# Layer 0 adaLN as columns in a two-layer diffusion backbone: modulation in place after the transpose, layer 0 weights in long runs, first x tiles ahead of the adaLN weights

**Trace summary.** The page is one execution under the profiler, slowest core; times in us unless marked ns, Lnnn a source line. Parts: engine busy times, 40 slices in busy tenths (PEclk is TensorE's granted clock), DMA queues, the critical chain, the costliest instruction groups (busy, mean ns, idle before and its releaser), DMA issues.

```text
span 1071.6 us, 20316 instructions; the slowest of 8 cores (1060.9 to 1071.6 us)
## 1 busy us (share of the span) xinstructions
PE 960.6 (90%) x6821; PEld 394.0 (37%) x6821; DVE 593.4 (55%) x1019; ACT 708.9 (66%) x950; POOL 90.9 (8%) x155
## 2 busy tenths in 40 slices
PE   4968988889899998999999997899899999998996
PEld 1333444533233332332444454343343333333333
DVE  3448886754434334433667775363425765565666
ACT  3147764589899998999867775412123768687443
POOL 6022110000000000000011011010100010000112
PEclk9989999999999999999999998999899999999999
DMA  9995653592121120601233437220536350211156
GB/s 176 160 194 98 139 89 51 80 154 59 41 52 43 44 50 1 123 11 40 80 118 119 157 120 157 99 24 6 84 84 147 127 91 2 69 41 60 65 175 233
DMA packets 61362, 98.15 MB, mean 92 GB/s; under 512 B 17703, under 2 KB 40743, under 8 KB 60749
## 3 DMA queue, kind: packets, MB, share of 16 engines
q0 software_dynamic: 37648, 30.08, 20.4%
q1 hardware_dynamic: 23614, 66.77, 19.4%
HBM read 98.28 MB, written 18.91 MB: 109 GB/s over the span
## 4 chain that ended last, share of the span: by engine, by line
PE 65%; ACT 13%; DVE 9%; issue 8%; DMA 4%; another core or an unknown queue 1%; ACTq 0%; DVEq 0%; POOL 0%; POOLq 0%; SPq 0%
PE PS L1775 8%; PE PS L875 6%; ACT ARENA L948 6%; PE PS L1687 5%; PE PS L890 5%; PE PS L1129 4%; PE PS L1112 4%; PE PS L1752 3%; PE PS L902 3%; PE PS L1787 3%; DMA YT<-w_ada 3%; PE PS L1430 3%; PE PS L1807 3%; PE PS L1181 2%; PE PS L919 2%
## 5 line engine op out<-in xcount | busy, mean ns | idle before, releaser
L948 ACT ACTIVATE ARENA<-PS 128x1024 bf16<-128x1024 f32 x292 | 273.9, 1049 | 11.1 <-PE PS L875 9.4
L875 PE MATMUL PS<-ARENA 64*128 64x512 bf16 x576 | 114.0, 388 | 12.1 <-ACT ARENA L948 8.4
L1775 PE MATMUL PS<-HT,W 128*128 128x512 bf16 (+1 forms) x416 | 95.8, 377 | 1.3 <-DVE ARENA L1698 1.2
L890 PE MATMUL PS<-ARENA 128*64 128x512 bf16 x584 | 93.0, 398 | 0.2 <-ACT ARENA L948 0.2
L1869 ACT ACTIVATE ARENA<-PS 128x1024 bf16<-128x1024 f32 (+1 forms) x68 | 65.3, 984 | 33.6 <-PE PS L1787 33.5
L875 PEld LDWEIGHTS PS<-ARENA 64*128 64x128 bf16 x576 | 31.8, 93 | 120.2 <-issue 120.2
L985 DVE TENSOR_SCALAR YT<-PS,VT 128x512 bf16<-128x512 f32 (+1 forms) x20 | 13.9, 696 | 99.7 <-PE PS L919 99.7
L1129 PE MATMUL PS<-ARENA,YT 128*128 128x512 bf16 x288 | 67.4, 388 | 0.2 <-issue 0.2
L1112 PE MATMUL PS<-HT,W 128*128 128x512 bf16 (+1 forms) x320 | 65.0, 358 | 0.0
L1687 PE MATMUL PS<-W,YT 128*128 128x512 bf16 x256 | 57.1, 379 | 4.6 <-DVE YT L1923 4.6
L902 PE MATMUL PS<-ARENA 128*32 128x256 bf16 x1168 | 59.4, 280 | 0.8 <-DVE ARENA L976 0.8
(11 more groups left out here) (234 smaller groups left out, 1654.8 us busy)
## 6 DMA issues: line engine op xcount, KB each, us to landing
YT<-w_ada POOLq DMA_DIRECT2D x12, 1024.0 KB, 11.8
XTB<-x SPq DMA_DIRECT2D x16, 512.0 KB, 4.5
xs<-ARENA SPq DMA_DIRECT2D x16, 512.0 KB, 2.9
ARENA<-xs SPq DMA_DIRECT2D x12, 512.0 KB, 5.0
out<-ARENA SPq DMA_DIRECT2D x12, 512.0 KB, 3.0
ARENA<-ARENA SPq DMA_DIRECT2D x64, 82.7 KB, 2.1
ARENA<-x SPq DMA_DIRECT2D x10, 512.0 KB, 4.4
ARENA<-ARENA SPq DMA_DIRECT2D x64, 65.8 KB, 2.0
```

Source lines behind the costliest of these rows:

```text
L875: m = pe.matmul(to, k, QT[64 * h:64 * (h + 1), p, b * 512:(b + 1) * 512], start=True, stop=True)
L890: pe.matmul(bank(4 + u % 2)[64 * h:64 * (h + 1), :], VA0[:, kt, 128 * h:128 * h + 64], PTs[n % NPT][:, h, :], start=first, stop=last)
L948: act.activation(PTs[n % NPT], PSt[n % 2][:, :].rearrange("p (a n) -> p a n", a=2), AF.Exp, scale=0.125).then_inc(at_e, 1)
L1775: m = pe.matmul(bank(6 + f % 2)[:, 0:tn], Wn[:, k, w0:w0 + 128], HT[:, k, t0:t0 + tn], start=(k == 0), stop=(k == KC - 1))
```

**Starting point.**

- time, median of 3 runs: 1087.9 us (1072.89 to 1090.21)
- the profiled execution's own time: 1073.17 us
- its span, slowest core / all cores: 1071.6 us / 1060.9 to 1071.6 us
- TensorE busy: 960.6 us (90%)
- ScalarE busy: 708.9 us (66%)
- VectorE busy: 593.4 us (55%)
- GpSimd busy: 90.9 us (8%)
- chain that ended last: TensorE 65%, ScalarE 13%, VectorE 9%, issue 8%, DMA 4%
- granted TensorE clock, mean by core: 0.974 to 0.982

**Computes.**

```python
def adaln(cond, w, b):
    m = jax.nn.silu(cond) @ w + b
    return jnp.split(m, 3, axis=-1)
...
    shift, scale, gate = adaln(c[:, None, :], w_ada, b_ada)
    cshift, cscale, cgate = adaln(c_ctx, w_ada, b_ada)
    h = rms_norm(x, norm_g) * (1 + scale) + shift
    hc = rms_norm(xc, norm_g) * (1 + cscale) + cshift
    u = h @ w_in
    a_val, a_gate = u[..., :A_WIDTH], u[..., A_WIDTH:AB_Q_OFF]
    ...
    q = axial_rope(rms_norm(q, qn_g))
    k = axial_rope(rms_norm(k, kn_g))
    y_b = blocked_attn(q, jnp.concatenate([ck, k], axis=1), jnp.concatenate([cv, v], axis=1))
    y_a = conformer_conv(a_val, a_gate, conv_w, conv_b, ln_g, ln_b)
```

**Modification.** The adaLN slots become the stationary operand of products with two moving columns (latent and context), so that scale and shift come out with features on the partitions: 32 products of 2 columns for each slot. VectorE only multiplies an x tile by its reciprocal root (`dve_norm0`); after the transpose, HT is scaled and shifted in place, a block at a time (`dve_modulate0`), with one value of each kind per partition. For block 0 this goes in two halves of four feature chunks; for the others it stands behind the second query or key turn (the third in block 0). The adaLN weights and most of layer 0's input weights are laid out so that each partition reads one run (16 KB for an adaLN slot, before 2 KB pieces; 16 KB for a half of the convolution weights, before 1 KB pieces). The first adaLN load waits for x tile 1, x tiles 4 to 7 wait for the second half of the convolution weights, and VectorE builds the rotary tables ahead of the first normalised tiles.

```diff
...
+    w_ada_d = [din("w_ada0", [6, 128, KC * 512]), din("w_ada1", [6, 128, KC * 512])]
...
+    w_in_d = [din("w_in0", [128, KC * AB_IN]), din("w_in1", [D, CD_IN])]
...
+    ADA_ORDER = [2, 0, 3, 1]
...
 
     def sp_x0(sp, t):
         if t in (6, 7):
-            sp.wait_ge(ad_pe, 6)
-        elif t >= 4:
+            sp.wait_ge(ad_pe, 3)
+        if t >= 4:
             sp.wait_ge(nm_hb, t - 3)
         sp.dma_start(out=xn0(t), in_=xsrc(0, t)).then_inc(d_x[xslot('norm0', t)], 16)
...
+    def x_bank(t):
+        return 5 - t if t < 4 else 5
+
     def act_ht(act, n, t):
 
         act.wait_ge(nm_tr, n + 1)
-        bk = (4 if n == 1 else 5) if n < NT else 7
+        bk = x_bank(n)
         act.activation(HT[:, :, t * 128:(t + 1) * 128], bankb(bk).rearrange("p (k q) -> p k q", k=KC), AF.Copy).then_inc(nm_ev, 1)
 
...
-    def dve_modulate0(dve, t):
+    def dve_norm0(dve, t):
         dve.wait_ge(nm_rs, t + 1)
-        if t == 16:
-            dve.wait_ge(ad_a, 4)
-            dve.wait_ge(ad_s, 6)
-        dve.scalar_tensor_tensor(xn0(t), xn0(t), RS[:, t:t + 1], A0[wsel(t)], op0=ALU.mult, op1=ALU.mult).then_inc(nm_t, 1)
-        dve.wait_ge(nm_t, t + 1)
-        if t >= 2:
+        if t in (4, 5):
+            dve.wait_ge(ad_pe, 2)
+        if t >= 6:
             dve.wait_ge(nm_tr, t - 1)
         if t >= 8 and t % 4 == 1:
             dve.wait_ge(px_out, 5 * (t // 4 - 1))
-        dve.tensor_tensor(HB0[t % 2], xn0(t), S0[wsel(t)], op=ALU.add).then_inc(nm_hb, 1)
+        hb = HBF[t] if t < 4 else HB0[t % 2]
+        dve.tensor_scalar(hb, xn0(t), RS[:, t:t + 1], None, op0=ALU.mult).then_inc(nm_hb, 1)
+
+    def dve_modulate0(dve, b, k0, k1):
+
+        t0, tn = BLOCKS[b]
+        w = wsel(4 * b)
+        dve.wait_ge(nm_ev, min(4 * b + 4, NT))
+        for k in range(k0, k1):
+            m = dve.tensor_scalar(HT[:, k, t0:t0 + tn], HT[:, k, t0:t0 + tn], A0C[:, k, w:w + 1], S0C[:, k, w:w + 1],
+                                  op0=ALU.mult, op1=ALU.add)
+        m.then_inc(ht_md, 1)
 
     def pe_transpose0(pe, t):
         pe.wait_ge(nm_hb, t + 1)
         if t >= 4:
             pe.wait_ge(nm_ev, t)
-        elif t >= 2:
-            pe.wait_ge(nm_ev, t - 1)
-        elif t == 1:
-            pe.wait_ge(ad_s, 4)
-        hb = HBS[t] if t < 4 else HB0[t % 2]
-        bk = 4 if t in (1, 3) else 5
+        hb = HBF[t] if t < 4 else HB0[t % 2]
+        bk = x_bank(t)
         for k in range(KC):
             m = pe.transpose(bankb(bk)[:, k * 128:(k + 1) * 128], hb[:, k * 128:(k + 1) * 128], identb[:])
         m.then_inc(nm_tr, 1)
...
     def sp_setup(sp):
         sp.dma_start(out=ident32[:], in_=ident_d).then_inc(d_id, 16)
         sp.dma_start(out=VL[0:NV, :], in_=vecs).then_inc(d_vl, 16)
-        sp.dma_start(out=ROWS32[0:1], in_=ada0_rows_d.rearrange("(o r) n -> o r n", o=1)).then_inc(d_rw, 16)
-        sp_x0(sp, 0)
         sp.dma_start(out=ROPE, in_=rope_d.rearrange("a p n -> p a n")).then_inc(d_rope, 16)
-        for t in range(1, 4):
+        for t in range(4):
             sp_x0(sp, t)
         sp.dma_start(out=MASK32[:], in_=mask32_d).then_inc(d_cw4, 16)
         sp.dma_start(out=W4T[:], in_=conv_w4_d).then_inc(d_cw4, 16)
 
     def pool_setup(pool):
         pool.memset(NHB[:], -0.5)
+        pool.wait_ge(d_x[1], xt_at['norm0', 1])
         for i in (2, 0, 3, 1):
-            pool.dma_start(out=SLOT[SLOT_OF[i]], in_=w_ada_d[0].rearrange("(k q) n -> q k n", q=128)[:, :, i * 512:(i + 1) * 512]).then_inc(d_pl[SLOT_OF[i]], 16)
+            pool.dma_start(out=SLOTF[SLOT_OF[i]], in_=w_ada_d[0][i]).then_inc(d_pl[SLOT_OF[i]], 16)
         for half in range(2):
-            wload(pool, W0, [d_cg, d_w0][half], w_in_d[0], 512 + 256 * half, 256, 512 + 256 * half)
-            wload(pool, W0, [d_cg, d_w0][half], w_in_d[0], 256 * half, 256, 256 * half)
-        pool.dma_start(out=WKV, in_=w_in_d[0].rearrange("(k q) n -> q k n", q=128)[:, :, 1536:1792]).then_inc(d_kv, 16)
-        wload(pool, W1, d_w1, w_in_d[0], 1024, 512)
+            pool.dma_start(out=WCVF[half], in_=w_in_d[0][:, 4096 * half:4096 * (half + 1)]).then_inc([d_cg, d_w0][half], 16)
+        pool.dma_start(out=WKV.rearrange("p k n -> p (k n)"), in_=w_in_d[0][:, 8192:10240]).then_inc(d_kv, 16)
+        pool.dma_start(out=W1f, in_=w_in_d[0][:, 10240:14336]).then_inc(d_w1, 16)
...
+        pe.wait_ge(su_dve, 4)
+        for i, blk in enumerate(ADA_ORDER):
+            pe.wait_ge(d_pl[SLOT_OF[blk]], 16)
+            for c in range(4):
+                o = 8 * (1 - blk // 2) + 2 * c
+                for k in range(KC):
+                    m = pe.matmul(bank(6 + blk % 2)[:, o:o + 2], SLOT[SLOT_OF[blk]][:, k, c * 128:(c + 1) * 128], SCB[:, k, :],
+                                  start=(k == 0), stop=(k == KC - 1))
             m.then_inc(ad_pe, 1)
-        for t in range(4):
-            pe_transpose0(pe, t)
+            for t in [(0,), (1, 2), (3,), ()][i]:
+                pe_transpose0(pe, t)
...
+        dve.tensor_copy(SCB[:], SC32[:, 0:16].rearrange("p (w k) -> p k w", w=2)).then_inc(su_dve, 1)
+        o_dve(dve.tensor_scalar(SC1[:], VT[:, V_SC:V_SC + KC], 1.0, None, op0=ALU.add))
 
...
         dve.wait_ge(d_rope, 16)
...
-        dve.wait_ge(ad_s, 2)
-        dve.wait_ge(ad_pe, 1)
-        scale(0, 0, 2)
-        dve.wait_ge(ad_a, 1)
+        dve.wait_ge(o_dve.sem, k)
         for t in range(4):
-            scaled(t, 0)
-        dve.wait_ge(ad_pe, 2)
-        scale(1, 0, 6)
+            dve_norm0(dve, t)
+        for half in range(2):
+            ks = slice(4 * half, 4 * half + 4)
+            dve.wait_ge(ad_pe, 2 * half + 2)
+            k = o_dve(dve.tensor_tensor(A0C[:, ks, :], bank(6 + half)[:, 0:8].rearrange("p (k w) -> p k w", w=2),
+                                        SC1[:, ks].unsqueeze(2).broadcast_to([128, 4, 2]), op=ALU.add))
+            dve.tensor_tensor(S0C[:, ks, :], bank(6 + half)[:, 8:16].rearrange("p (k w) -> p k w", w=2),
+                              VT[:, V_SH + 4 * half:V_SH + 4 * half + 4].unsqueeze(2).broadcast_to([128, 4, 2]), op=ALU.add)
+            dve.wait_ge(o_dve.sem, k)
+            k = o_dve(dve.tensor_tensor(A0C[:, ks, :], A0C[:, ks, :],
+                                        VT[:, V_NG + 4 * half:V_NG + 4 * half + 4].unsqueeze(2).broadcast_to([128, 4, 2]), op=ALU.mult))
+            dve.wait_ge(o_dve.sem, k)
+            dve_modulate0(dve, 0, 4 * half, 4 * half + 4)
         dve.tensor_copy(SCRW, SC32[:, 0:16].rearrange("p (w k) -> p k w", w=2).unsqueeze(2).broadcast_to([128, 8, 64, 2])).then_inc(ad_w, 1)
...
         for t in range(4):
             act_square0(act, t)
-        shift(0, 0, 0, 3)
-        shift(1, 0, 4, 4)
-        shift(0, 1, 1, 7)
-        for t in range(3):
+        for t in range(4):
             act_ht(act, t, t)
-        shift(1, 1, 6, 8)
...
     def pool_row_load(pool, r):
         if r == 0:
-            pool.wait_ge(ad_pe, 8)
+            pool.wait_ge(ad_pe, 4)
         else:
             pool.wait_ge(ar_pe, r)
-        l, c0 = (0, 2048 + 512 * r) if r < 2 else (1, 512 * (r - 2))
-        pool.dma_start(out=SLOT[1], in_=w_ada_d[l].rearrange("(k q) n -> q k n", q=128)[:, :, c0:c0 + 512]).then_inc(d_ar, 16)
+        l, blk = (0, 4 + r) if r < 2 else (1, r - 2)
+        pool.dma_start(out=SLOTF[1], in_=w_ada_d[l][blk]).then_inc(d_ar, 16)
...
+        pool.dma_start(out=W0[:], in_=w_in_d[0][:, 14336:22528].rearrange("q (k n) -> q k n", k=KC)).then_inc(d_w0, 16)
...
     def sp_l0(sp):
+        sp.wait_ge(d_w0, w0_at['conv'])
         sp_x0(sp, 4)
...
-                if cc == 0:
-                    pe.wait_ge(nm_ev, min(4 * b + 4, NT))
+                if cc == 0 and b > 0:
+                    pe.wait_ge(ht_md, b + 2)
                 if n == 0:
-                    pe.wait_ge(d_cg, 32)
+                    pe.wait_ge(d_cg, 16)
                 if n == 2:
                     pe.wait_ge(d_w0, w0_at['conv'])
                 if n > 0:
                     pe.wait_ge(cv_sg, n)
                 for k in range(KC):
-                    m = pe.matmul(bank(0)[:, 0:bn], W0[:, k, 512 + cc * 128:512 + (cc + 1) * 128], HT[:, k, b0:b0 + bn],
+                    if n == 0 and k % 4 == 0:
+                        pe.wait_ge(ht_md, 1 + k // 4)
+                    m = pe.matmul(bank(0)[:, 0:bn], WCV[cc // 2][:, k, (cc % 2) * 128:(cc % 2 + 1) * 128], HT[:, k, b0:b0 + bn],
                                   start=(k == 0), stop=(k == KC - 1))
...
-                    m = pe.matmul(bank(VBANK[n % 2])[:, 0:bn], W0[:, k, cc * 128:(cc + 1) * 128], HT[:, k, b0:b0 + bn],
+                    m = pe.matmul(bank(VBANK[n % 2])[:, 0:bn], WCV[cc // 2][:, k, 256 + (cc % 2) * 128:256 + (cc % 2 + 1) * 128], HT[:, k, b0:b0 + bn],
...
                 pe.wait_ge(d_kv, 16)
-                pe.wait_ge(ad_a, 4)
-                pe.wait_ge(ad_s, 6)
...
                 if b == 0:
-                    dve_modulate0(dve, 4 + cc)
+                    dve_norm0(dve, 4 + cc)
...
             for i in range(5):
```

(105 more changed lines are left out.)

**Effect.** The edit hardly moved the run time (+0.5%).

In runs made side by side the changed kernel took 1079.46 us (median) and the kernel before 1074.58 us. The ratio is 1.005, with a 95% interval of 1.0033 to 1.0067: slower by half a per cent, where 1062 us had been forecast, from 1046 to 1078.

The account below looks back on a forecast made before the run. Loads were taken to bound the kernel up to about 66 us, then VectorE and the q/k chain, TensorE close behind. Terms 3 + 2 + 5 + 1 = 11 us off the profiled 1073 gave 1062 us, range 1046 to 1078.

Parts of the forecast that it names:

- Loads bound the first 66 us, and the wide adaLN products hide under them.: Up to about 66 us: loads, not products, set the time; adaLN broadcasts and wide products leave TensorE, which hides them.
- The convolution weights land near 59 us instead of 66.6, and longer runs are worth 2 us.: Opening loads: x tiles 4 to 7 go behind the convolution weights, landing near 59 us; faster casting queue counted 2 us.
- The load of tile 4 stands ahead of the second sigmoid and takes back most of 7 us; 3 us are kept.: Before the third gate product: ScalarE squares tile 4 first, so a load of 5 to 8.5 us returns; 3 us kept.
- Of 5 us saved on VectorE in a block, 1.5 us reach the chain, 5 us in all.: Blocks after the opening loads: cheaper modulation saves VectorE some 5 us each; TensorE busy, so perhaps 1.5 us reaches the chain.
- A wait of 9.50 us for a later adaLN load, of which 1 us may go.: A later adaLN load: its 9.50 us wait in the chain may shrink by 1 us.
- Everything from 226 us on merely moves.: From 226 us to the end: the work only shifts in time, with no gain counted there.
- The strongest way to not being faster: Tiles 4 to 7 compete with key, value, query weights, squares delay sigmoids; first block 10 us later, 1073 us or more.

**Why the prediction was wrong.**

The main cause: the change made two gains and lost both at once. It brought the convolution weights 11 us earlier; but x tiles 4 to 7 are issued only when those weights are in, and TensorE stands still for 9.6 to 11.4 us, until the first of them has landed and has been squared. And it took work off VectorE, which made the convolution parts of blocks 1 to 3 shorter by 7.2 us (35.6 to 28.4, and 26.8 to 27.8 in the kernels made from the changed one; the kernel before with the long runs stays at 35.5, and with the casting loads behind x tile 1 at 35.7); but the modulation in place, 2.67 us a block, was put between the turns (norm and rotation of keys and queries), where VectorE sets the pace, and the turns became longer by 7.7 us (84.7 to 92.4). Without the hold on the x tiles the changed kernel took 0.999 of the kernel before instead of 1.005; with three of the modulations moved ahead of the turns 0.998; with both 0.9935.

This explains why nothing was gained, and 3.1 us of loss up to the first exp of attention (225.3 to 228.4 us, median of the eight cores). The median span grew by 7.0 us; the other 3.9 us arise in attention and behind it, and their cause is open.

Point by point (a gated product is the product of the convolution's value with its sigmoid, on VectorE, four to a block; positions are medians of the cores):

- *Loads bound the first 66 us, and the wide adaLN products hide under them.* Right. After the change TensorE waits 30.7 us for the four adaLN slots, and the products aren't on the chain of waits.
- *The convolution weights land near 59 us instead of 66.6, and longer runs are worth 2 us.* Too small. On the slowest core they landed at 55.0 us instead of 66.4 (51.5 to 55.2 us over the cores). The casting queue took 72.8 us instead of 85.8 us for 11.21 MB, and no row of before had shown a rate for such runs. That layout alone, in the kernel before, made the kernel slower (1.0063), as its large packets held back the first x tiles; with the casting loads behind x tile 1 as well it took 0.9966.
- *The load of tile 4 stands ahead of the second sigmoid and takes back most of 7 us; 3 us are kept.* This step failed in size; its mechanism was right. 8.5 us had been the upper end of the load, from the median of loads of x in the first 130 us. It took 11.35 us, with the key, value and query weights still in the casting queue (1.32 MB against 1.30 MB of the x queue from 55 to 67 us), and 15.5 us lie between the first two gated products (53.7 and 69.2) where 3.5 us do once the tiles aren't held (58.8 and 62.3). With square, sigmoid and a product of 3.57 us at half the clock behind the stall, where 1.73 is usual, it cost 12 us. Together with the 2 us for long runs, 5 us had been counted up to the fourth gated product; it came 2.6 us later than before.
- *Of 5 us saved on VectorE in a block, 1.5 us reach the chain, 5 us in all.* This is the step that failed in kind. The work taken off and the work put in were netted over the whole block, and one share of the net was let through to the chain; but a block has two parts with different limits. In the convolution part VectorE, once under way, keeps up with TensorE, which needs 3.9 us for a gate and a value product with a transpose; after the change VectorE waits 2.55 us for each. Only at the first tile of a part had TensorE waited for the old modulation (7.2 us in three waits, now 4.1 in two, on the slowest cores), so that of the 1.8 us saved on each of nine tiles, 16 us in all, 7.2 us reached the chain, part of it as a higher granted clock. In the turns VectorE is the limit. There 3 x 2.67 + 2.13 = 10.1 us were added and 1.8 us fell away (one tile in block 0), and the turns grew by 7.7 us, nearly all of it. From the fourth gated product to the first exp the kernel took 150.2 us before and 150.7 us after, 0.5 us lost where 5 had been counted as saved. With seven eighths of the modulation left out of blocks 1 to 4 it took 140.8 us, and with three of four moved ahead of the turns 143.7 us.
- *A wait of 9.50 us for a later adaLN load, of which 1 us may go.* This was no wait of that size. The chain counts from the load's issue; what TensorE stood still for is in the view of waits, and there it is 0.6 us (TensorE in the kernel before, 190 to 235 us; us in total, times, longest):

```profile
PE PS L529 <- DMA YT<-w_ada: 0.6, 1, 0.6
```

- *Everything from 226 us on merely moves.* Nearly. From the first exp to the end the cores took 840.0 us before (1065.3 - 225.3), 843.9 after, 843.3 without the hold on x, 843.5 with three modulations moved, 843.2 with most of the modulation left out, and 840.8 with both edits. The kernel before with the long runs alone took 838.8, and with the casting loads behind x tile 1 as well 841.1. So most kernels with the columns are 3 to 4 us longer here, in one execution each; no run settles why. The granted clock of the whole span differs too (0.974 to 0.982 before, 0.966 to 0.979 after), but the kernel with 838.8 us had 0.966 to 0.975.
- *The strongest way to not being faster* named the competition of tiles 4 to 7 with the weights and the squares ahead of the sigmoids, at 10 us. That is half of what happened; the cost of the modulation's place was in no rival. The change was held most likely to stay within 2%, and it did.

**What to carry to other kernels.**

Before counting what an engine saves, find for each stretch which engine waits for which, and don't net work taken off in one stretch against work added in another: here less than half of the first reached the chain, and nearly all of the second. An operation is best put where its engine waits. A load that is held back to make room for another comes back in full as a serial wait if anything in program order ahead of the next product needs it. Where one queue's packets become much larger, issue what the other queue must bring first, or hold the large ones until it is in.

**What the runs showed of the hardware.**

- Casting loads with 16 KB runs took 72.8 us of the 16 engines for 11.21 MB written, those with 1 and 2 KB runs 85.8 us: 15% less, at 2251 packets instead of 14192. In the other kernels with the long runs and all of these bytes it was 67.9 to 70.1 us.
- The same packets hold back the SyncE queue. With the long runs alone, beside casting packets of 7.6 KB, that queue sent 205 packets in 10 us, one for one (205 and 205), and moved 0.21 MB, as they were small ones of 1.0 KB; in the kernel before, beside casting packets of 1.0 KB, it had sent 563, of 1.9 KB. A tile of x took up to 47.76 us from issue to landing, against 14.7 us in the kernel before.
- Eight scale-and-shift operations of 128 x 512 in bf16 took 2.67 us back to back, 0.33 us each, though each lasts 407 ns by itself: they overlap.
- Behind a wait of 11.0 us TensorE was granted 0.50 of its clock for 3.7 us: eight matmuls of 128 x 512 took 3.57 us, and 1.73 us at the full clock.
